# Loading x ahead of w_mod in a two-layer diffusion trunk

### What is the reference?

```python
def ada_params(cond, w_mod, b_mod):
    mod = jax.nn.silu(cond) @ w_mod + b_mod          # w_mod: 1024 x 3072 per layer
    shift, scale, gate = jnp.split(mod[:, None, :], 3, axis=-1)
    return shift, scale, gate
...
    h = jnp.sin(z @ w1.astype(f32) + b1.astype(f32)) # hyena_filters
    h = jnp.sin(h @ w2.astype(f32) + b2.astype(f32))
...
        hp = rmsnorm(xp, norm_g[i]) * (1.0 + sc_p) + sh_p
        hs = rmsnorm(xs, norm_g[i]) * (1.0 + sc_s) + sh_s
        ...                                          # the mixer of the layer: yp, ys
        xp = xp + gt_p * yp
        xs = xs + gt_s * ys
```

### What does the change do?

SyncE issues the nine loads of x before the first three loads of w_mod instead of after them. Nothing else is changed; no engine's program but SyncE's differs, and the loads move the same bytes to the same places.

```diff
             for d, src in ((fw1[0:EMB, :], T["f_w1"]), (fw2[0:FO, :], T["f_w2"]), (fb[0:FO, :], T["f_b"]), (f_z[0:EMB, :], T["zT"])):
                 sp.dma_start(d, src).then_inc(z_in, 16)
-            for i in range(3):
-                sp.dma_start(wm[i], T["w_mod"][i]).then_inc(wm_in[i], 16)
             for t in range(NT):
                 src = T["x_prompt"] if t == PROMPT else T["x_sample"][t * P:(t + 1) * P, :]
                 sp.dma_start(xs[:, t, :], src).then_inc(x_in[t], 16)
+            for i in range(3):
+                sp.dma_start(wm[i], T["w_mod"][i]).then_inc(wm_in[i], 16)
             for s in range(3):
                 sp.wait_ge(wm_used, s + 1)
                 sp.dma_start(wm[s], T["w_mod"][3 + s]).then_inc(wm_in[s], 16)
```

### What did one profiled run look like?

The page is one execution under the profiler, slowest core; times in us unless marked ns, Lnnn a source line. Parts: engine busy times, 40 slices in busy tenths (PEclk is TensorE's granted clock), DMA queues, the critical chain, the costliest instruction groups (busy, mean ns, idle before and its releaser), DMA issues.

```text
span 1654.5 us, 20351 instructions
## 1 busy us (share of the span) xinstructions
PE 1561.9 (94%) x8050; PEld 1234.0 (75%) x8050; DVE 683.4 (41%) x1136; ACT 467.0 (28%) x770; POOL 91.2 (6%) x108
## 2 busy tenths in 40 slices
PE   7898999999999998999999899999999999999997
PEld 1388898898833443458788787887888999998786
DVE  4322223132231524366667666675542222223544
ACT  3422112111111110044444443444542111111311
POOL 2410000000022120100000000000000000000000
PEclk9988999999989999999999999999999999999999
DMA  9310222223130103310000000003231001010611
GB/s 373 129 52 30 76 107 103 93 89 117 69 133 4 57 31 152 100 54 6 15 5 5 19 5 14 0 0 107 79 126 30 27 27 40 28 29 12 241 52 51
DMA packets 29821, 111.16 MB, mean 67 GB/s; under 512 B 3371, under 2 KB 7599, under 8 KB 26064
## 3 DMA queue, kind: packets, MB, share of 16 engines
q1 hardware_dynamic: 28048, 103.46, 17.5%
q10 hardware_dynamic: 1728, 7.08, 1.0%
HBM read 93.86 MB, written 16.66 MB: 67 GB/s over the span
## 4 chain that ended last, share of the span: by engine, by line
PE 86%; DVE 7%; ACT 2%; DMA 2%; issue 2%; SPq 0%; POOL 0%; DVEq 0%; PEld 0%; POOLq 0%; ACTq 0%; PEldq 0%
PE bank L476 61%; PE bank L845 12%; PE bank L767 3%; PE bank L668 3%; PE bank L912 2%; PE bank L760 1%; DVE amax L1490 1%; PE bank L617 1%; PE bank L625 1%; DVE SCR L1497 1%; ACT KV L952 1%; DMA H<-w_oo_in 1%; DMA WR<-w_io_in 1%; DMA H<-w_mod_in 0%; PE bank L693 0%
## 5 line engine op out<-in xcount | busy, mean ns | idle before, releaser
L476 PE MATMUL bank<-H_r,WR_r 128*128 128x384 f32 x1728 | 352.9, 336 | 1.8 <-DVE H_r L1602 1.2
L476 PEld LDWEIGHTS bank<-H_r,WR_r 128*128 128x128 f32 x1728 | 302.6, 188 | 6.7 <-issue 4.5
L476 PE MATMUL bank<-H_r,SCR_r 128*128 128x384 f32 x480 | 161.7, 337 | 0.0
L476 PE MATMUL bank<-SCR 128*128 128x128 f32 x1168 | 141.3, 275 | 2.3 <-DVE H L1503 2.3
L476 PEld LDWEIGHTS bank<-SCR 128*128 128x128 f32 x1168 | 135.7, 192 | 3.2 <-issue 3.2
L476 PE MATMUL bank<-KV,WR 128*128 128x512 f32 (+3 forms) x352 | 126.5, 509 | 1.6 <-ACT KV L1131 1.3
L1170 ACT ACTIVATE SCR<-bank,nmax 128x1152 f32<-128x1152 f32 (+1 forms) x72 | 81.0, 1126 | 148.2 <-DVE nmax L1491 148.2
L476 PE MATMUL bank<-H_r,WX_r 128*128 128x384 f32 x384 | 100.4, 342 | 5.6 <-PEq L560 3.3
L845 PE MATMUL bank<-H_r,WR_r 128*128 128x512 f32 x432 | 100.7, 396 | 3.6 <-DVE SCR L1635 3.6
L476 PEld LDWEIGHTS bank<-KV,WR 128*128 128x128 f32 (+1 forms) x352 | 57.3, 171 | 62.7 <-issue 52.5
L845 PEld LDWEIGHTS bank<-H_r,WR_r 128*128 128x128 f32 x432 | 82.8, 192 | 21.3 <-DVE SCR L1635 3.8
(11 more groups left out here) (245 smaller groups left out, 2234.7 us busy)
## 6 DMA issues: line engine op xcount, KB each, us to landing
H<-w_mod_in SPq DMA_DIRECT2D x6, 2048.0 KB, 12.2
WR<-w_mod_in SPq DMA_DIRECT2D x12, 1024.0 KB, 4.8
SCR<-w_in_in SPq DMA_DIRECT2D x20, 512.0 KB, 3.4
SCR<-x_sample_in SPq DMA_DIRECT2D x16, 512.0 KB, 12.5
WR<-w_io_in SPq DMA_DIRECT2D x16, 512.0 KB, 3.4
sp_rows<-SCR SPq DMA_DIRECT2D x9, 512.0 KB, 2.6
KV<-sp_rows SPq DMA_DIRECT2D x9, 512.0 KB, 7.3
WR<-tf_in SPq DMA_DIRECT2D x4, 1024.0 KB, 4.9
```

The costliest lines, as they stand in the source:

```text
L476: last = nc.tensor.matmul(out, l, r, start=(n == 0), stop=(n == len(pairs) - 1))
```

### How long did it take before?

| What | Value |
|---|---|
| median of 3 executions | 1655.39 us (1650.34 to 1655.46) |
| span of the profiled execution | 1654.5 us |
| busy: TensorE, VectorE, ScalarE, GpSimd | 1561.9, 683.4, 467.0, 91.2 us |
| chain that ended last, shares | TensorE 86%, VectorE 7%, ScalarE 2%, DMA 2% |
| TensorE waits for the first slice of w_mod | 1.53 us |
| TensorE waits for the first copy (fourth product) | 4.04 us |

### What was expected?

TensorE was taken to wait for a transfer, then a chain through four engines. 1655.4 us plus 11.3 us for x ahead of w_mod's first slice gave 1666.7 us; predicted 1666.5 us, range 1661 to 1670 us.

### Did it help?

The kernel now needs 0.71% more time.

The changed kernel took 1665.65 us (median of 4 executions, 1663.02 to 1668.48), against 1652.93 us for the kernel before on the same chip (median of 4, 1650.34 to 1655.46). The ratio is 1.0071 with a 95% interval of 1.0048 to 1.0094: slower by 0.71%, or by 0.0071 x 1652.93 = 11.7 us. The forecast was 1666.5 us, with a range of 1661 to 1670 us.

A forecast was written before the change was run, and what follows sets the result against it.

The forecast's parts named there:

- The queue keeps its order: DMA queue: loads served in order, so 4.72 MB of x at 419 GB/s delays w_mod's first slice 11.3 us, to near 23.0 us.
- The rival: DMA engines interleave the loads; first slice slips only about 4 us, kernel takes 1659 us; chance of within 0.3%: 0.07.
- The delay is handed on: Behind w_mod's first slice: first product, hidden layer, sine, squares, copies and last three products all shift by the same 11.3 us.
- Early x brings nothing: ScalarE's squares start when the second sine is done, not when x lands, so early x pays nothing back.
- Nothing for the clock: TensorE after the longer idle time: nothing added for its clock, though it could move the sum by a microsecond or two.

### Why was the prediction right, and which term was short?

**The main cause.** The changed kernel is 0.71% slower (1665.65 against 1652.93 us; ratio 1.0071, interval 1.0048 to 1.0094) because 4.72 MB of x now pass through the DMA queue ahead of slice 0 of w_mod, for which TensorE waits. Slice 0 lands at 23.35 us in place of 11.69 us, and TensorE idles 13.37 us for it in place of 1.53 us. Two runs show that it is this: with four of the nine tiles ahead (2.1 MB) the first product started at 16.97 us, between 11.83 us before and 23.48 us after, and the kernel was 0.36% slower; with slice 0 put first again, x behind it, and the load of w_lat moved forward, the kernel took 1.0005 times the time before (0.9991 to 1.0020). With slice 0 put first alone 0.34% was left, for another reason, which stands below.

**The queue keeps its order: right.** The prediction took 4.72 MB at 419 GB/s, 11.3 us; the measured delay of slice 0 is 11.66 us. The rival, in which the transfers interleave and slice 0 slips by about 4 us, did not happen. The Trainium skill, "DMA: Bandwidth & Descriptors", section "Queues, rings and completion order", states that on each DMA engine descriptors are consumed in ring order. By that rule, the trace agrees: the same eight loads of x landed 20.2 us after issue behind w_mod and 7.3 us after issue ahead of it.

**The delay is handed on: right.** The prediction let hidden layer, second sine, squares, copies and the last three products shift as one. They did: the second hidden layer by 10.92 us, the squares by 10.92 us, the fourth product by 10.92 us. That is 0.7 us less than slice 0 itself, by the shorter first product that is told below.

**Early x brings nothing: right.** x was there by about 18.5 us, but its first square began at 42.3 us, because ScalarE runs its program in order and the squares stand behind the second sine, which depends on slice 0 through the second hidden layer. With the squares moved ahead of that sine, and the loads as changed, the squares ran from 17.9 to 27.3 us and TensorE's 4.04 us of idle time before the fourth product were gone.

**Nothing for the clock: the term that was short.** The prediction added nothing for TensorE's clock after the longer idle time, and said that this could move the sum by a microsecond or two. The longer idle time itself cost nothing: behind 13.37 us in place of 1.53 us the first product took 9.06 us in place of 9.79 us, and the view gives a granted clock of 1.00 for both. What was added came later: 1.3 us in the last three products (23.66 against 22.34 us), at a granted clock of 0.50 for a stretch longer, behind an idle time of 4.04 us that both kernels have, and about 0.7 us up to the end of the latent products, the layer input times w_lat. There the trace is 12.9 us behind, not 11.3 us. That the change brought the 1.3 us is not shown: with four of the nine tiles ahead the same three products took 22.09 us behind the same 4.04 us, and in the two runs with slice 0 first products two to six took 37.26 and 35.88 us behind nearly the same gap (4.82 and 4.49 us).

By medians the kernel lost 12.7 us, by the ratio 11.7 us. The predicted 1666.5 us stood 0.9 us off the measured time partly because it was added to 1655.4 us, while the kernel before had a median of 1652.93 us beside the changed one; the predicted difference was smaller than either measured one. That much of the closeness is luck.

**What the theory behind the forecast left out.** Slice 0 is not the only thing that can be late in this stage. With slice 0 first and x behind it, the last three products were done only 1.2 us later than before, and yet the kernel was 0.34% slower. The third product was late (44.6 us, where about 42 us was expected), so the load of w_lat that waits for it was late, and GpSimd's split of w_lat (into a rounded part and the rest) then ran into VectorE's operation for the gains, which took 4.28 us in place of 0.17 us. With the load of w_lat moved forward as well, the gains took 0.17 us, the last product ended 1.4 us earlier, and the cost was gone within the noise (ratio 1.0005, 0.9991 to 1.0020). In the changed kernel itself this is no part of the cost: its split ended at 74.73 us and its gains began at 78.70 us.

### What carries over to other kernels?

Order the loads of a queue by when their first consumer can really start, read from the chain, and not by when the data is first named in the program: here x could have been used early only if its consumer had not stood behind work that needs w_mod. A load ahead of the one that the first engine waits for cost its bytes divided by the rate of the queue here (11.66 us for 4.72 MB), and the delay was handed on, while the same loads behind that one fell into time in which TensorE idled anyway and left no measurable cost, once w_lat was moved too. When a load moves, follow the transfers that are issued behind it too: a transfer that comes later can push another engine's long operation into a short one on the path.

### What did the runs show of the hardware?

VectorE's operation for the gains, with both inputs in SBUF, took 0.17 us alone and 4.28 us when GpSimd's two-input split of 128 x 4352 elements was under way; it ended 0.04 us after the split did. The operation just before it, which reads one input from PSUM, took 0.21 us under the same split. The Trainium skill, "SBUF — State Buffer", section "Who interferes with whom", states that a VectorE instruction with two SBUF inputs contends with a GpSimd instruction that reads SBUF. By that rule, the trace agrees: of the two operations only the one with two SBUF inputs was held.

An idle time of TensorE cost more than its length. The 4.04 us ahead of the fourth product were followed by a granted clock of 0.50 (1.2 GHz). With the squares moved ahead of the second sine there was no gap, the granted clock stayed at 1.00, and products two to six took 34.44 us, against 13.89 + 4.04 + 23.66 = 41.6 us in the changed kernel: 7.2 us for a gap of 4.04 us. In the kernel before, with the same gap, the three products behind it took 22.34 us in place of 23.66 us, so the price of a gap varied by over a microsecond.
